# Sample attention inside a gate stage that runs by feature block, one output-projection and norm stage, and the residual normalised in the down stage

### What is the reference?

```python
def _merge(oa, ob, ga, gb, w_br_a, w_br_b, w_o):
    m = jax.nn.sigmoid(ga) * (oa @ w_br_a) + jax.nn.sigmoid(gb) * (ob @ w_br_b)
    return m @ w_o
...
def _sample_mixer(x, cache_a, caches_b, w_in, sink_a, w_br_a, w_br_b, w_o):
    n, t, _ = x.shape
    ...
    oa = jnp.einsum('nkgqs,nskd->nqkgd', p.astype(v_all.dtype), v_all).reshape(n, t, A_Q)
    ...
    for g, ((win, dil), cache) in enumerate(zip(B_DIL, caches_b)):
        hs = slice(g * B_SLOTS, (g + 1) * B_SLOTS)
        ...
        idx = jnp.maximum(kp - (PAST_LEN - lb), 0)
        s = jnp.einsum('nqhd,nqjhd->nhqj', qb[:, :, hs], k_all[:, idx],
                       preferred_element_type=jnp.float32) * SCALE
        p, lse = _softmax_lse(jnp.where(kp >= 0, s, NEG))
        outs.append(jnp.einsum('nhqj,nqjhd->nqhd', p.astype(v_all.dtype), v_all[:, idx]))
        ...
    ob = _combine_groups(outs, lses)
    return _merge(oa, ob, ga, gb, w_br_a, w_br_b, w_o), kv_a, kv_b

def _post_layer(x, mix, conv_prev, ln1_g, ln1_b, w_up, conv_w, conv_b, w_down, ln2_g, ln2_b):
    h = _layernorm(ALPHA * x + mix, ln1_g, ln1_b)
    u, v = jnp.split(h @ w_up, 2, axis=-1)
    ...
    f = (jax.nn.gelu(a, approximate=False) * v) @ w_down
    return _layernorm(ALPHA * h + f, ln2_g, ln2_b), ext[:, t:]
```

### What does the change do?

`attn_sample` and `mix_ln1` become one stage, `mixing`.

- The sample keys come from the host side already turned and cut to the rows that are read (`ka`, `k0`, `kb`), the values as one array with one row run per partition (`vt`). The transposes of keys, their evictions and the bf16 scratch are gone; the first key chunks are loaded during `proj_attn`.
- The gate stage runs feature block by feature block (8), each over four 512-row tiles and the 64 sample columns of the gates: 32 steps through a ring of six PSUM banks. `mT` holds all rows. Gate and branch weights come block by block.
- Between steps TensorE takes one phase of sample scores (after steps 0, 2, 3, 4, 5, 7 and 9), the transposes of the probabilities (13 to 16) and the values of one or two samples (19 to 31), in banks 6 and 7.
- Then all 17 row blocks have their output projection, residual, statistics, normalise and transposes, one after another through three pairs of banks.
- The residual is stored before it is normalised; its mean and scale stay in `rn`. The down stage loads it, ACT normalises it and POOL applies gain and shift. Before, ACT wrote an f32 copy and POOL scaled and shifted it in `mix_ln1`.

```diff
-        attn_sample(K)
-        mix_ln1(K)
+        K.d_stc = K.sem("d_stc")
+        K.d_wu = [K.sem("d_wu%d" % q) for q in range(3)]
+        mixing(K)
...
+def _sample_caches(ca, cb1, cb2, cb3):
+    kv = [np.empty((NS, 19, 128, 128), np.float32) for _ in range(2)]
+    for w in range(2):
+        kv[w][:, 0] = ca[:, :, w].reshape(NS, 128, 128)
+        kv[w][:, 1:3] = cb1[:, :, w].reshape(NS, 128, 2, 128).transpose(0, 2, 1, 3)
+        for gi, (c, r) in enumerate(((cb2, 4), (cb3, 16))):
+            d = c[:, :, w].reshape(NS, 128, r, 2, 128)[:, :, 0:4]
+            kv[w][:, 3 + 8 * gi:11 + 8 * gi] = d.transpose(0, 3, 2, 1, 4).reshape(NS, 8, 128, 128)
+    k = kv[0].transpose(3, 0, 1, 2)
+    ka = k[:, :, 0].reshape(128, 4, 512).transpose(1, 0, 2)
+    k0 = k[:, :, 1:3].reshape(128, 8, 512).transpose(1, 0, 2)
+    kb = k[:, :, 3:19].reshape(128, 4, 4, 4, 512).transpose(3, 1, 2, 0, 4).reshape(16, 4, 128, 512)
+    return dict(ka=np.ascontiguousarray(ka), k0=np.ascontiguousarray(k0), kb=np.ascontiguousarray(kb),
+                vt=np.ascontiguousarray(kv[1].transpose(0, 2, 1, 3)).reshape(NS, 128, 19 * 128))
...
-            casts = [("cb2", n, 0) for n in range(8, NS)] + [("cb3", n, 0) for n in range(NS)]
-            NCAST = len(casts)
-
-            def cast_next(x):
-                nm, n, v = casts[x]
-                pool.dma_start(out=K.kv_scr[nm][v][n], in_=I[nm][n].rearrange("(m r) c -> m r c", r=4 if nm == "cb2" else 16)[:, 0:4, 256 * v:256 * v + 256]).then_inc(d_kv, 16)
...
-                elif x == 1:
-                    pool.dma_start(out=K.K0[:, :, :], in_=I["cb1"].rearrange("n m c -> m n c")[:, :, 0:256]).then_inc(d_pre, 16)
+                elif x in (1, 3, 5):
+                    i = (x - 1) // 2
+                    pool.dma_start(out=K.KB[i][:, :, :], in_=I["kb"][i].rearrange("n p b -> p n b")).then_inc(K.d_kb[i], 16)
...
+                elif x in (48, 49, 50, 51):
+                    if x == 48:
+                        pool.wait_ge(p_pj, len(pieces))
+                    i = x - 45
+                    pool.dma_start(out=K.KB[i][:, :, :], in_=I["kb"][i].rearrange("n p b -> p n b")).then_inc(K.d_kb[i], 16)
+                    if x < 50:
+                        f = x - 48
+                        pool.dma_start(out=K.Wgm[f].rearrange("p (x y) b -> p x (y b)", x=4), in_=I["wm"][f].rearrange("x p b -> p x b")).then_inc(K.d_wgm[f], 16)
 
...
+def mixing(K):
...
+    phases = [("g", 0, 0), ("g", 0, 1), ("A", 0, 0), ("A", 1, 0), ("0", 0, 0), ("g", 1, 0), ("g", 1, 1)]
+    phase_slot = {0: 0, 2: 1, 3: 2, 4: 3, 5: 4, 7: 5, 9: 6}
+    value_slot = {19: (0, 1), 20: (2,), 21: (3,), 22: (4,), 23: (5, 6), 24: (7,), 25: (8,), 26: (9,), 27: (10, 11), 28: (12,), 29: (13,), 30: (14,), 31: (15,)}
...
+            def load_chunk(i):
+                g4, r = (i - 7) // 4, (i - 7) % 4
+                if r < 3:
+                    pool.wait_ge(p_ch, 3 * g4 + r + 1)
+                else:
+                    pool.wait_ge(p_sp, g4 + 1)
+                pool.dma_start(out=K.KB[i % 7][:, :, :], in_=I["kb"][i].rearrange("n p b -> p n b")).then_inc(d_kb[i % 7], 16)
...
+                if k == 10:
+                    pool.wait_ge(p_sp, 7)
+                    pool.memset(Pb[:, :, 1344:1408], 0.0)
+                    pool.memset(Pab_[:, 0, 768:832], 0.0).then_inc(o_pad, 1)
+                    for n in range(NV):
+                        load_values(n)
+                if k - 1 in value_slot:
+                    for n in value_slot[k - 1]:
+                        if n + NV < NS:
+                            load_values(n + NV)
...
+                pool.wait_ge(v_gt, 2 * (k + 1))
+                pool.tensor_tensor(out=mT[:, f, t * 512:(t + 1) * 512], in0=sg[2 * s_][:, 0, :], in1=sg[2 * s_ + 1][:, 0, :], op=ADD).then_inc(o_m, 1)
+            for q, (s0, n) in enumerate(subs):
+                pool.wait_ge(v_z, 2 * (q + 1))
+                pool.dma_start(out=h_scr[s0:s0 + n, :], in_=xs4[q % 4][0:n, 0, :]).then_inc(d_zs[q % 4], 16)
...
+            def free(u):
+                if u < 6:
+                    return
+                w = u - 6
+                f, r = w // 17, w % 17
+                if r == 0:
+                    pe.wait_ge(a_sg, 9 * f + 1)
...
+                    if k < 2:
+                        pe.wait_ge(a_sg, a_of(f, t, k))
...
+                        pe.wait_ge(v_gt, v_of(f, t, k - 2))
...
+                else:
+                    pe.matmul(bank(b), idb[:, :], MD, start=True, stop=True)
+                    for q in range(4):
+                        i = 8 * g + 4 * c + q
+                        pe.wait_ge(d_kb[i % 7], 16 * (i // 7 + 1))
+                        for x in range(4):
+                            ins = pe.matmul(bank(b, 512, 0, 32 * x, 32 * x + 32), Qsp[:, 6 + 2 * g + c, 4 * q + x, :], K.KB[i % 7][:, x, :],
+                                            start=False, stop=True, skip_group_check=True)
+                        if q < 3:
+                            ins.then_inc(p_ch, 1)
+                ins.then_inc(p_sp, 1)
...
+            def values(n):
+                r0 = (n % 4) * 32 + (n // 4) * 8
+                v_ = Vr[n % NV]
+                pe.wait_ge(d_vr[n % NV], 16 * (n // NV + 1))
+                for pc in range(4):
+                    pe.matmul(bank(6, 8, pc * 128 + r0), v_[:, 0, :], PTa[:, 2 * pc, r0:r0 + 8], start=False, stop=True, skip_group_check=True)
+                for c in range(2):
+                    for s in range(9):
+                        vs_ = 1 + c if s == 0 else 3 + 8 * ((s - 1) // 4) + 4 * c + (s - 1) % 4
+                        ins = pe.matmul(bank(7, 8, c * 128 + r0), v_[:, vs_, :], PTb[:, c * 12 + s, r0:r0 + 8],
+                                        start=False, stop=True, skip_group_check=True)
+                ins.then_inc(p_val, 1)
...
+            for k in range(NF * NTL):
+                f, t = k // NTL, k % NTL
+                t0 = t * 512
+                W = Wgm[f % 3]
+                if t == 0:
+                    pe.wait_ge(d_wgm[f % 3], 16 * (f // 3 + 1))
+                    if f == 0:
+                        pe.wait_ge(d_br[0], 32)
+                    if f == 2:
+                        pe.wait_ge(d_br[1], 96)
+                    free(u_s(f))
+                    for ab in range(2):
+                        for kc in range(8):
+                            ins = pe.matmul(bank(u_s(f) % 6, 64, 64 * ab), W[:, kc, ab * 128:(ab + 1) * 128], hT[:, kc, SEQ:NT], start=(kc == 0), stop=(kc == 7))
+                    ins.then_inc(p_g, 1)
+                for ab in range(2):
+                    u = u_t(f, t, ab)
+                    free(u)
+                    for kc in range(8):
+                        ins = pe.matmul(bank(u % 6), W[:, kc, ab * 128:(ab + 1) * 128], hT[:, kc, t0:t0 + 512], start=(kc == 0), stop=(kc == 7))
+                    ins.then_inc(p_g, 1)
+                u = u_t(f, t, 2)
+                free(u)
+                for c in range(4):
+                    ins = pe.matmul(bank(u % 6), Wbr[f][:, c, :], oaT[:, c, t0:t0 + 512], start=(c == 0), stop=(c == 3))
+                ins.then_inc(p_g, 1)
+                u = u_t(f, t, 3)
+                free(u)
+                for c in range(2):
+                    ins = pe.matmul(bank(u % 6), Wbr[f][:, 4 + c, :], obT[:, c, t0:t0 + 512], start=(c == 0), stop=(c == 1))
+                ins.then_inc(p_g, 1)
+                if k in phase_slot:
+                    scores(phase_slot[k])
+                if k == 13:
+                    pe.wait_ge(v_pA, 1)
+                    pe.wait_ge(o_pad, 1)
+                    pe.wait_ge(a_se, 4)
+                    for pc in range(4):
+                        pe.transpose(bank_bf(6)[:, pc * 256:pc * 256 + 128], Pab_[:, 0, pc * 192:pc * 192 + 128], idb[:, :])
+                        ins = pe.transpose(bank_bf(6)[:, pc * 256 + 128:pc * 256 + 256], Pab_[:, 0, pc * 192 + 128:pc * 192 + 256], idb[:, :])
+                    ins.then_inc(p_pt, 1)
+                if k == 14:
+                    pe.wait_ge(v_pB, 1)
+                    pe.wait_ge(a_pB, 1)
...
+                if k == 19:
+                    pe.wait_ge(v_pt, 2)
+                    pe.wait_ge(a_pt, 2)
+                    new_values()
+                for n in value_slot.get(k, ()):
+                    values(n)
+
+            def out(q):
+                s0, n = subs[q]
+                if q >= 3:
+                    pe.wait_ge(v_z, 2 * (q - 2))
+                for hf in range(2):
+                    for kc in range(8):
+                        ins = pe.matmul(bank(2 * (q % 3) + hf, 512, 0, 0, n), mT[:, kc, s0:s0 + n], Wo[:, kc, hf * 512:(hf + 1) * 512],
+                                        start=(kc == 0), stop=(kc == 7))
+                    ins.then_inc(p_out, 1)
...
+            def h_tr(q):
+                n = subs[q][1]
+                pe.wait_ge(a_hn, q + 1)
+                if q >= 1:
+                    pe.wait_ge(v_hT, q)
```

(161 more changed lines are left out.)

772 lines of the change are left out of this document (262 added, 510 removed).

### What does the profiler show before the change?

One profiled execution on the slowest core, in us unless ns is written; L12 is line 12 of the kernel. 1 busy time (PEld: TensorE's weight loads), 2 busy tenths in 40 slices (PEclk: granted clock), 3 DMA queues, 4 the chain that ended last, 5 costly groups with the idle time before them and its releaser, 6 DMA issues. The chain is left out here.

```text
span 1350.6 us, 24992 instructions; the slowest of 8 cores (1337.8 to 1350.6 us)
## 1 busy us (share of the span) xinstructions
PE 1120.2 (83%) x7416; PEld 568.8 (42%) x7416; DVE 678.4 (50%) x1377; ACT 585.0 (43%) x1178; POOL 440.4 (33%) x708
## 2 busy tenths in 40 slices
PE   2779996788876935969696973899999999999996
PEld 1546652334444412434343433444444444444443
DVE  0346563767773321342525252366666666446655
ACT  1457542656664421252525244455555555321111
POOL 2424454878652311281736435011111110000000
PEclk9989997999995967979798997899999999999998
DMA  9996659999733899280816312234434121223331
GB/s 152 137 144 149 152 142 153 126 113 122 100 67 93 166 141 189 43 178 11 168 32 135 65 47 68 40 63 73 86 63 79 32 34 31 78 74 125 112 107 63
DMA packets 146997, 133.44 MB, mean 99 GB/s; under 512 B 63366, under 2 KB 124018, under 8 KB 146802
## 3 DMA queue, kind: packets, MB, share of 16 engines
q0 software_dynamic: 67632, 64.70, 31.6%
q1 hardware_dynamic: 79234, 67.14, 20.4%
HBM read 147.39 MB, written 34.40 MB: 135 GB/s over the span
## 5 line engine op out<-in xcount | busy, mean ns | idle before, releaser
L1585 PE MATMUL psum<-arena 128*128 128x512 bf16 (+1 forms) x1760 | 315.6, 343 | 0.0
L632 PE MATMUL psum<-arena 128*128 128x512 bf16 (+3 forms) x952 | 213.1, 362 | 6.9 <-ACT arena L730 5.2
L1585 PEld LDWEIGHTS psum<-arena 128*128 128x128 bf16 x1760 | 148.4, 98 | 167.2 <-issue 1.7
L1602 PE MATMUL psum<-arena 128*128 128x512 bf16 (+1 forms) x748 | 163.7, 382 | 4.3 <-DVE arena L1682 3.3
L632 PEld LDWEIGHTS psum<-arena 128*128 128x128 bf16 (+1 forms) x952 | 95.6, 118 | 77.2 <-issue 28.4
L1694 DVE SCALAR_TENSOR_TENSOR arena<-arena 128x512 f32<-128x512 f32 x88 | 66.1, 752 | 123.1 <-ACT arena L1657 121.8
L1405 DVE TENSOR_TENSOR arena<-psum,arena 128x512 f32<-128x512 f32 (+1 forms) x80 | 44.2, 593 | 162.1 <-PE psum L1313 113.6
L724 ACT ACTIVATE arena<-psum,arena 128x256 bf16<-128x256 f32 (+1 forms) x320 | 116.4, 458 | 12.0 <-DVE arena L851 12.0
L851 DVE TENSOR_REDUCE arena<-psum 128x2 f32<-128x512 f32 (+1 forms) x160 | 90.3, 606 | 48.9 <-PE psum L682 48.0
L1602 PEld LDWEIGHTS psum<-arena 128*128 128x128 bf16 (+1 forms) x748 | 73.9, 99 | 93.2 <-issue 7.4
L1649 ACT COPY arena<-psum 128x512 f32<-128x512 f32 x88 | 51.6, 587 | 123.2 <-PE psum L1585 114.1
(11 more groups left out here) (195 smaller groups left out, 1580.0 us busy)
## 6 DMA issues: line engine op xcount, KB each, us to landing
arena<-wup POOLq DMA_DIRECT2D x22, 512.0 KB, 6.2
arena<-cb POOLq DMA_DIRECT2D x40, 256.0 KB, 7.3
arena<-xp SPq DMA_DIRECT2D x16, 512.0 KB, 6.0
h_scr<-arena POOLq DMA_DIRECT2D x16, 512.0 KB, 4.0
arena<-h_scr SPq DMA_DIRECT2D x16, 512.0 KB, 4.0
y_p<-arena SPq DMA_DIRECT2D x16, 512.0 KB, 2.9
cb_k<-cb POOLq DMA_DIRECT2D x24, 256.0 KB, 5.4
arena<-cb_k SPq DMA_DIRECT2D x24, 256.0 KB, 4.5
```

What stands on the lines that cost most here:

```text
L632: ins = pe.matmul(bank(pc["i"] % 2, pc["n"], 0, 0, pc["ntok"]), pc["x"](kc), pc["W"][:, kc, pc["c0"]:pc["c0"] + pc["n"]], start=(kc == 0), ...
L1585: ins = pe.matmul(bank(2 * (c % 4) + part, TT_), wu[j % 3][:, kc, part * 128:(part + 1) * 128], hTv[:, kc, t0:t0 + TT_], start=(kc == 0), ...
L1602: ins = pe.matmul(bank(b0 + hf, 512, 0, 0, n), gT[:, j, s0:s0 + n], Wd[j][:, hf * 512:(hf + 1) * 512], start=(j == 0), stop=(j == NJ - 1))
```

### How fast was the old version?

| what | before |
|---|---|
| time, median of 3 runs (range) | 1356.98 us (1348.44 to 1358.24) |
| the profiled execution: its own time, and the span of its slowest core | 1352.09 us, 1350.6 us |
| spans of the eight cores | 1337.8 to 1350.6 us |
| busy share of the span: PE, DVE, ACT, POOL | 83%, 50%, 43%, 33% |
| mean granted TensorE clock of the slowest core | 0.929 |
| PE busy in 100 us to 200 us, 450 us to 550 us, 850 us to 1100 us | 97.6 of 100, 60.0 of 100, 248.9 of 250 us |
| PE, sample scores of two dilated groups (L1020), 64 matmuls | 19.2 us busy |
| PE, sample values (L1267 and L1270), 352 matmuls | 13.5 us busy |
| PE, transposes of sample keys (L991), 304 | 24.6 us busy |
| PE waits in `mix_ln1` for ACT's normalise (L1282 on L1347), 8 times | 36.6 us |
| PE wait for the first gate matmul (L1307), once | 31.5 us |
| POOL, residual scale and shift (L1244 and L1246), 17 of each | 40.2 and 39.9 us busy |
| DMA in 400 us to 560 us: bytes, mean rate | 21.45 MB, 134 GB/s |

### Did it help?

Change in run time: -6.2%.

The changed kernel takes 1272.70 us (median of 4 runs, lowest 1271.21) against 1357.61 us; the ratio is 0.938 (95% interval 0.9325 to 0.9438), 85 us less. The profiled execution has its slowest core at 1269.7 us, the others from 1242.9 us.

A forecast was written before the change was run, and what follows sets the result against it. The prediction took PE as the longest engine, with DVE setting the output blocks: gates 212 us, blocks 78, projection, wait and last chain 12, boundary 10, sum 312 instead of 424, 112 less; expected 1248 us, range 1226 to 1282.

The forecast's parts named there:

- the gate stage: From the prompt attention's end: 32 steps at 4.75 us (152 us) plus sample work, entry and waits, 212 us on PE.
- the bursts of softmax: Gate stage: ACT and DVE bursts of some 6 us, not wholly covered by six banks; within 14 us of waits.
- the output part: After the gates: 17 blocks at about 4.6 us, set by DVE, 78 us; projection, first wait and last chain 12; boundary 10.
- The stage boundary: Between the output part and the feed-forward stage: 10 us.
- the whole gain ahead of the feed-forward stage: From the prompt attention's end to the first feed-forward matmul: 312 us instead of 424 us, 112 us less.
- hidden, up to 5 us: Down stage: POOL's 4.7 us a block fits under PE's about 9.5 us, costing up to 5 us at its start.
- The rival for that loss: Down stage, from the experiments, not the prediction: DVE and GpSimd slow each other, and that sets the round; no chance given.
- The forecast's way to a slower kernel: Gate stage: low clock doubles gate steps, 152 us more, about 1397 us; slower by over 1% had chance 0.02.

### Why was the prediction right in sign and size, and where it missed?

The forecast was 1248 us (1226 to 1282), a gain near 110 us; measured were 1272.7 us, a gain of 85 us. The gain is the difference of two numbers, and the forecast had each of them wrong, in opposite directions. That the time lies in the range is in part luck: the forecast's saving of 112 us ahead of the feed-forward stage with the measured loss of 55 us behind it gives about 1301 us (an estimate from these numbers), outside the range.

**Main cause of the gain.** The sample attention no longer has a stage of its own. The kernel before needed 96.5 us from the end of the prompt's attention to its first gate matmul (averages of the cores), and on its slowest core TensorE was busy in 51 of some 97 us there and stood still for the last 31.5 us, up to the stage's end, while gate and branch weights were being loaded. The changed kernel starts its gates after 10.2 us, and the sample's loads and matmuls run between gate steps. That is 86 of the 145 us by which the feed-forward stage begins earlier (844.1 to 698.9 us). Another 47 us come from the gate and output work, 328.5 us before and 281.3 us after with the sample scores inside it, and 12 us lie ahead of both, in the prompt's attention.

Three runs undo one piece each of the changed kernel; the kernel before had the pieces in another arrangement, so they need not add up to its difference. With the same matmuls and bytes but all sample values at the end of the gate stage the kernel took 1306.3 us, 34 us more, and TensorE waited 35.4 us for value loads instead of 6.7; with all sample scores at the start of the stage it took 1304.0 us, 32 us more, and TensorE waited 25.9 us for key loads instead of 3.5. In both the gate stage itself was 30 us longer. So the place of the sample work between the gate steps is worth some 30 us for each half. With the residual's f32 copy, gain and shift put back into the output stage that stage was 33 us longer. The other pieces, the key transposes (24.6 us of TensorE before), the waits at tile ends for ScalarE (36.6 us before), the wait for the gate weights, and one stage boundary less, were read from the traces and not tried one by one.

**Right: the gate stage.** The forecast took 32 steps at 4.75 us and some 60 us of sample work, entry and waits, 212 us. The trace of the slowest core has 4.76 us a step and 205 us from the end of the prompt's attention (413.6 us) to the first output matmul (618.9 us). Waits for key chunks (3.5 us) and values (6.7 us) were together 10.2 us; the gate matmuls waited 0.3 us for ScalarE, so the bursts of softmax, for which the forecast had a share of 14 us of waits, cost TensorE next to nothing. That the ring of six banks is the reason was not tried.

**Roughly right: the output part.** The forecast was 100 us for 17 blocks, sample projection, tail and boundary, bound by VectorE at 4.6 us a block. On the slowest core it took 93 us. The stage boundary was 2.15 us instead of 10, because the store of the raw residual no longer trails behind GpSimd: with GpSimd's gain and shift put back ahead of the store TensorE waited 19.5 us at this boundary. VectorE ran nearly without a gap through most blocks, 4.2 to 4.6 us apart (two intervals on this core were 9.4 and 7.3 us).

**Too small: the whole gain ahead of the feed-forward stage.** The slowest core reached that stage at 711.7 us instead of 848.7, 137 us earlier, where 112 was forecast. Of the 25 us between them the two parts above are 14, and the prompt's attention ended 11 us earlier (413.6 against 424.9 us), which the forecast did not count. Part of these 11 us is spread between executions: averaged over the cores the attention ended at 407.4 us here, at 411 to 415 us in the six other runs, which share its code, and at 419.1 us before. What shortened it was not tried; the copies of keys into the HBM scratch are gone from it.

**Wrong: "hidden, up to 5 us" in the down stage.** The step compared GpSimd's 4.7 us a block with TensorE's 9.5 us and concluded that the new work fits. Each engine's busy time did fit (GpSimd's was 5.5 us). The down stage nevertheless went from 177.5 to 233.0 us, 55 us instead of at most 5. The new normalise tied the engines into a loop of waits: the load of residual block i+2 was issued behind the wait for output i-1; ScalarE waited for that load (up to 10.4 us) ahead of the square root of block i; and output i needed that root. One round took 12.86 us against TensorE's 9.66. Two runs show it by opening the loop at two places, each with one move. With ScalarE's normalise of the residual issued behind the output's, the kernel took 1232.3 us and a round 9.95 us. With only the load issued earlier, it took 1227.1 us, and the stage 177 to 179 us on six of eight cores.

**The rival for that loss.** VectorE's last addition took 3.18 us instead of 1.23 while GpSimd's addition ran. With GpSimd's gain and shift left out, the addition was back at 1.23 us, but a round still took 10.75 us, the stage 205.5 us and the kernel 1248.1 us. So the loop alone costs 28 of the 55 us and the contention lengthens it by the other 27. With the loop open the contention costs little: the stage took 188 us with ScalarE's order changed and 180 us with the load issued earlier, 11 and 3 us above the kernel before. There the cores differ by it: those with 12 to 14 long additions of 17 took 188 to 192 us, those with 4 to 9 took 177 to 180 us.

**The trade as a whole.** Moving the residual saved 33 us in the output stage and cost 55 us in the down stage; undoing that part alone gave 1249.2 us, 23 us faster than the change as built. With the load issued earlier the move is worth having: 1227.1 us against 1249.2 us.

The forecast's way to a slower kernel, gate steps of double length at the low clock, did not happen: a step took 4.76 us, and the granted clock was 0.95 and 0.97 of full speed in the two halves of the gate stage.

### What carries over to other kernels?

When work moves to a stage "where an engine has time", busy times are half the question: follow one block through the queues and add up the round from a buffer's release back to itself, with each in-order queue's own order in it. Issue a prefetch for a later block ahead of the wait for the current one, or its consumer behind the current block's work: these gave back 45 and 40 us here, each alone; both together were not run. Loads that would be waited for in one place are worth spreading between steps of a stage that is bound by matmuls: here some 30 us for each half of the sample work.

### What did the runs show of the hardware?

A VectorE addition of two SBUF operands (128x1024, f32) takes 1.23 us alone and 3.18 us when a GpSimd addition of the same shape is under way. In the changed kernel it started at 1156.54 us, GpSimd's ended at 1158.63 us, and VectorE's ended 1.09 us later, as if it had run only then. GpSimd waits in the same way when it comes second. Its addition took 3.14 us where its multiplication just before took 2.35 us: it began at 1155.49 us, when VectorE's multiplication (to 1156.44 us) was under way, and ended 2.19 us after that. In the run with the load issued earlier, on a core where VectorE's addition began first, that one took 1.22 us and GpSimd's multiplication beside it 3.14 us:

```profile
1136.02 1.22 DVE L1751 TENSOR_TENSOR arena<-arena 128x1024 f32<-128x1024 f32 x1
```
```profile
1136.32 3.14 POOL L1574 TENSOR_TENSOR arena<-arena 128x1024 f32<-128x1024 f32 x1 [4.76 <-ACT arena L1678]
```

In these rows who came first was not slowed. An operation of VectorE with one operand in PSUM was not slowed either: in the run with ScalarE's order changed the two of the second residual (L1736) took 1.27 us together while GpSimd's addition (1160.91 us, 3.16 us long) was under way, as they do without it. The Trainium skill, GPSIMD Engine Reference, section Key points, says that GpSimd shares its SBUF interfaces with VectorE and contends with VectorE instructions that have two SBUF inputs; the traces agree, and put 1.95 us on one such addition.
